# Part of the expert down-weight loads issued from ScalarE's DMA queue instead of SyncE's

**Profiler page.** How to read it: one execution, slowest core, us unless ns; L and a number is a source line. 1 busy time by engine, 2 the same in 40 slices (tenths; PEclk the granted TensorE clock), 3 DMA queues, 4 the chain that set the end, 5 groups by cost and what they waited for, 6 DMA issues and landing times.

```text
span 904.3 us, 10140 instructions
## 1 busy us (share of the span) xinstructions
PE 779.4 (86%) x4008; PEld 387.6 (43%) x4008; DVE 409.9 (45%) x911; ACT 176.6 (20%) x441; POOL 49.4 (5%) x99
## 2 busy tenths in 40 slices
PE   5999878999989985687799999899998998777676
PEld 4544344444455432233265544455445443333132
DVE  5979998713252110110079999982316211111011
ACT  4122324320111110010030342442002111110001
POOL 4300000400000000000030000000001000000000
PEclk9999999999999998898999999899999999898898
DMA  9723122089579999999992242204993999999995
GB/s 356 302 93 133 55 93 94 1 345 425 215 287 430 427 428 421 428 427 427 424 409 103 93 187 93 94 1 158 424 393 140 368 428 427 427 425 428 428 421 227
DMA packets 25475, 259.63 MB, mean 287 GB/s; under 512 B 3152, under 2 KB 3408, under 8 KB 5840
## 3 DMA queue, kind: packets, MB, share of 16 engines
q1 hardware_dynamic: 25136, 258.85, 69.4%
q10 hardware_dynamic: 288, 0.07, 0.0%
HBM read 257.86 MB, written 1.05 MB: 286 GB/s over the span
## 4 chain that ended last, share of the span: by engine, by line
PE 49%; DMA 26%; DVE 19%; issue 4%; ACT 1%; SPq 1%; ACTq 0%; DVEq 0%
DMA arena<-in_w_gate_up 17%; PE psum L1529 15%; PE psum L1919 7%; PE psum L1854 6%; DMA ringB<-in_w_down 5%; DMA hT<-in_w_down 4%; PE psum L1908 4%; PE psum L1743 3%; PE psum L1934 3%; DVE arena L1197 2%; PE psum L1564 2%; PE psum L1943 2%; DVE arena L1216 2%; DVE arena L1208 1%; DVE arena L1209 1%
## 5 line engine op out<-in xcount | busy, mean ns | idle before, releaser
L1529 PE MATMUL psum<-ringA,hT 128*128 128x512 f32 (+1 forms) x384 | 153.6, 557 | 0.8 <-issue 0.8
L1919 PE MATMUL psum<-ringA,arena 128*32 128x512 f32 x640 | 89.4, 711 | 42.3 <-DMA ringA<-in_w_gate_up 40.9
L1529 PEld LDWEIGHTS psum<-ringA,hT 128*128 128x128 f32 x384 | 70.3, 194 | 78.4 <-issue 78.4
L1443 DVE SCALAR_TENSOR_TENSOR arena<-arena,psum 128x256 f32<-128x256 f32 x16 | 6.7, 421 | 198.1 <-ACT arena L952 198.1
L1529 PE MATMUL psum<-ringA,arena 128*128 128x512 f32 (+1 forms) x176 | 72.3, 567 | 1.4 <-ACT arena L777 1.2
L1919 PEld LDWEIGHTS psum<-ringA,arena 128*32 128x32 f32 x640 | 25.6, 127 | 104.9 <-issue 104.9
L1908 PE MATMUL psum<-arena 128*128 128x128 f32 x512 | 62.5, 282 | 6.8 <-issue 4.1
L1908 PEld LDWEIGHTS psum<-arena 128*128 128x128 f32 x512 | 60.0, 196 | 19.6 <-issue 19.6
L1919 PE MATMUL psum<-arena 128*32 128x512 f32 x384 | 46.6, 628 | 18.7 <-DMA arena<-in_w_gate_up 16.3
L1854 PE MATMUL psum<-ringA,hT 128*128 128x512 f32 x128 | 56.7, 596 | 1.7 <-ACT hT L929 1.2
L1943 PE MATMUL psum<-arena 128*128 128x512 f32 x112 | 50.5, 594 | 0.0
(11 more groups left out here) (236 smaller groups left out, 942.8 us busy)
## 6 DMA issues: line engine op xcount, KB each, us to landing
ringA<-in_w_gate_up SPq DMA_DIRECT2D x40, 2048.0 KB, 24.8
arena<-in_w_gate_up SPq DMA_DIRECT2D x24, 2048.0 KB, 24.6
ringA<-in_w_mixing SPq DMA_DIRECT2D x43, 1024.0 KB, 9.3
ringB<-in_w_down SPq DMA_DIRECT2D x14, 2048.0 KB, 26.1
arena<-in_w_down SPq DMA_DIRECT2D x6, 2048.0 KB, 29.6
ssm_w<-in_w_down SPq DMA_DIRECT2D x6, 1024.0 KB, 31.6
hT<-in_w_down SPq DMA_DIRECT2D x6, 1024.0 KB, 33.6
arena<-in_w_down SPq DMA_DIRECT2D x6, 1024.0 KB, 35.7
```

What stands on the lines that cost most here:

```text
L1529: last = mm(dst, lhs(c), rhs(c), start=c == 0, stop=c == n - 1, **kw)
L1919: last = mm(psum[e * SLOT:(e + 1) * SLOT, par, :], gathered[:, c0 + c, e * SLOT:(e + 1) * SLOT], unit[:, e, :, c, :], start=c0 + c == 0, s ...
```

**Old kernel.**

| what | value |
| --- | --- |
| time, median of 3 runs | 905.45 us (903.73 to 907.41) |
| profiled execution's own time | 906.14 us |
| its span | 904.3 us |
| PE (TensorE matmul) busy | 779.4 us, 86% |
| DVE / ACT / POOL busy | 409.9 / 176.6 / 49.4 us |
| granted TensorE clock, mean | 0.956 |
| HBM read | 257.86 MB |
| hardware DMA queue of SyncE (q1) | 258.85 MB, 69.4% of 16 engines' span |
| chain that ended last | PE 49%, DMA 26%, DVE 19%, issue 4% |
| DMA arena<-in_w_gate_up in that chain | 17% |
| DMA ringB<-in_w_down / hT<-in_w_down in it | 5% / 4% |

**Reference program.**

```python
def hier_moe(h, w_router_group, w_router_expert, w_exp_gate, w_exp_up, w_exp_down):
    t = h.reshape(-1, d)                      # 256 tokens x 1024
    ...                                       # top-1 group, top-2 experts in it -> combine (256 x 32)
    out = jnp.zeros((n_tok, d), jnp.float32)
    for e in range(N_EXPERTS):                # 32 experts, D_EXPERT = 256
        hidden = jax.nn.silu(t @ w_exp_gate[e]) * (t @ w_exp_up[e])
        out = out + (hidden @ w_exp_down[e]).astype(jnp.float32) * combine[:, e:e + 1]
    return out.astype(h.dtype).reshape(bsz, seq, d)

def reference(x, ...):
    for l in range(DEPTH):                    # DEPTH = 2
        ...                                   # norm, mixer, residual
        h = rmsnorm(x, norm_ffn_g[l])
        x = x + hier_moe(h, ...)
    return x
```

**Patch.** Units are numbered from 0. The down loads of units 5 to 13 leave SyncE's program and are issued by ScalarE, which now also holds a DMA queue: two after each `down_lo(p)`, units 2p + 5 and 2p + 6, as long as they are below 14 (so units 5 and 6 after p = 0, and 13 alone after p = 4). Each waits for the same release of its buffer as before. SyncE keeps units 0 to 4, all gate/up units, and down units 14 and 15, which come behind all gate/up units as before. Sizes, buffers and computation stay as they are.

```diff
--- before.py
+++ after.py
@@ -598,9 +598,8 @@
                     if n == NUNIT - 4:
                         load_gate_up(n + 2)
                         load_gate_up(n + 3)
-                    if n > 4:
-                        load_down(n)
-                    load_down(n + 1)
+                for n in (NUNIT - 2, NUNIT - 1):
+                    load_down(n)
 
                 def reload(i, quad):
                     sp.wait_ge(more_free[l], i + 1)
@@ -959,6 +958,19 @@
                     act.wait_ge(down_psum, upto(l, down_psum, p + 1 if p < NQUAD - 1 else NQUAD + 3))
                     act.activation(down[:, 0:512], bank(2), ACT.Copy).then_inc(down_sbuf_lo, 1)
 
+                def load_down(n):
+
+                    k, rows = n % UNITS_B, w_down[l * NQUAD + n // 2, n % 2]
+                    act.wait_ge(down_free[k], use_b(l, n))
+                    if k < 2:
+                        act.dma_start(ringB[:, 2 * k:2 * k + 2, :].rearrange("p s n -> p (s n)"), rows).then_inc(down_loaded[k], 16)
+                    elif k == 2:
+                        act.dma_start(fourth_down, rows).then_inc(down_loaded[k], 16)
+                    else:
+                        for i in range(2):
+                            dst = (last_down, fifth_down)[k - 3][i]
+                            act.dma_start(dst[:, 0:2 * D], rows[:, 2 * i * D:2 * (i + 1) * D]).then_inc(down_loaded[k], 16)
+
                 gathered_out(0)
                 for p in range(NQUAD):
                     if p < NQUAD - 1:
@@ -968,6 +980,9 @@
                     if p == NQUAD - 2:
                         gate_tanh(p + 1, (p + 1) % 2)
                     down_lo(p)
+                    for n in (2 * p + UNITS_B, 2 * p + UNITS_B + 1):
+                        if n < NUNIT - 2:
+                            load_down(n)
                     if p == 2:
                         many = crowded(act, l)
```

**Forecast.** The prediction took the mixture-of-experts stage to be bound by its weight transfers. Longer TensorE tails, about +3.6 us in layer 0 and +3.9 in layer 1, gave 905.45 + 7.5 = 913 us, 80% range 908 to 919.

**Effect.** New time over old: 1.0168, so slower.

The changed kernel took 921.67 us (median of 4 runs, 917.21 to 922.43) against 904.61 us for the kernel before (903.73 to 907.41): ratio 1.0168, 95% interval 1.014 to 1.0195. The forecast was 913 us with a range of 908 to 919.

What follows compares the result with a forecast made beforehand.

Steps and rivals of the forecast that it cites:

- the stage is bound by transfers, whichever queue asks: Mixture-of-experts stage: every slice moves 409 to 430 GB/s, so a layer's last byte lands when the total has been carried.
- two down units pass ahead of the last gate/up units: End of each expert stage: down 12 and 13 land first, last gate/up about 9.8 us later; about +3.6 and +3.9 us.
- this is a matter of order and not of the queue: Expert stages: the change moves the order of landing, and with it the TensorE work left behind the last bytes.
- the sum ends with the two tails: Whole kernel: the longer ends of both layers' expert stages add 7.5 us to 905.45, giving 913 us.
- idleness might make it more: Last gate/up unit: possibly more than 913 us, as one such unit took 6.52 us instead of 3.64 behind 6.17 idle.

**Why the prediction was right in direction and less than half the size.**

**That the stage is bound by transfers, whichever queue asks: right.** Most whole slices showed 424 to 430 GB/s with one queue and with two, the lowest 409 with one and 419 with two. With units 5 to 11 on ScalarE's queue and only units 12 and 13 put back the kernel took 905.72 us against 906.27, although TensorE then waited up to 13.4 us for the second gate/up unit of a pair.

**That two down units pass ahead of the last gate/up units and lengthen the tail by 3.6 us in layer 0 and 3.9 in layer 1: right, but for when they are asked for.** The forecast put the last gate/up unit 9.8 us later, where down 13 had landed, with its own matmuls and both halves of the held-back down product still to do. Without the 2.8 us that the run had lost ahead of the stage it came 9.7 us later. The expert stages grew by 3.6 us (195.2 to 198.8) and 4.3 us (194.6 to 198.9). With the collision described below taken away, the kernel took 914.06 us, 7.8 us over the kernel before; the sum had said 7.5. (With the 3.49 us that half the down product took in layer 1, its term is 3.8 and not 3.9.) The forecast had ScalarE ask for down 12 and 13 early in the seventh quad, which began at 417 us; it asked at about 362 and 395 us, when the fifth and the sixth quad began. This does not change the sum, as the two units pass ahead in either case.

**That this is a matter of order and not of the queue: right.** With all loads on SyncE and down units 12 and 13 merely issued ahead of gate/up 14 and 15, the kernel took 922.85 us, near the change's 921.67, and the last gate/up unit of layer 0 came 179.3 us after the stage's first matmul, against 179.2 in the change and 169.5 before. The two totals are not made up alike: with one queue the expert stages grew by 5.0 and 5.9 us and the mixer by 3.9.

**That the sum ends with the two tails, 905.45 + 7.5 = 913 us: wrong, and this is the step that failed.** It added the lateness of layer 0's end once and took the mixer behind it as unchanged. But the mixer of layer 1 has work that is released by other events than the end of layer 0. GpSimd's seven operations for the output matrix C start when a load lands, at 465.8 us before and 468.4 after: that load is behind the same bytes in both kernels. VectorE's norm chain starts when the last scatter is done, at 460.9 before and 467.2 after. So the chain moved by 6.3 us and GpSimd by 2.7, and the 3.6 us between them, the longer tail, put the chain into GpSimd's work: six of its operations, on two values per partition, took 0.98 to 1.19 us, where each takes 0.17 us, and the chain with the u tile behind it (the first input of the state-space branch) took 11.6 us (467.2 to 478.8) instead of 4.7 (460.9 to 465.5). TensorE waits for that chain, so all 6.9 us were on the path. With GpSimd held back until the first u tile was made, the changed kernel took 914.06 us, 7.6 less than without. The same wait in the kernel before left its time as it was (906.87 against 906.27 us), and did not bind in its trace, as GpSimd started there behind the u tile anyway.

So the main cause of the measured +17 us (921.67 against 904.61) is that down units 12 and 13 of each layer are transferred before gate/up 14 and 15: about 7.8 us through the longer TensorE tail of the two layers, and about 7.6 us through a collision of VectorE and GpSimd that the longer tail of layer 0 sets off in layer 1. These two shares are measured against the 906.27 us that the kernel before took in the runs of the experiments; the remaining 1.7 us are the difference between its two medians and lie within its scatter, 900.4 to 908.4 us.

**That idleness might make it more, as a gate/up unit took 6.52 us instead of 3.64 behind 6.17 us of idleness: not in the changed kernel.** The mean granted clock fell from 0.956 to 0.936, and to 0.940 in the kernel with units 12 and 13 put back, which lost no time. The clock's two levels are 1.2 and 2.4 GHz. In the changed kernel a gate/up unit behind a wait of 4.40 us took 6.32 us at a granted clock of 0.57, mostly the lower level; in the middle of the stage such units (5.5 to 6.6 us) cost nothing, as the next transfer was still on its way. The last unit, which is in the tail, ran at 1.00, the upper level, in 3.64 us. With the same order on one queue it did add up: the last unit took 5.00 us in layer 0, at 0.72 behind a wait of 3.33 us, and 5.26 us in layer 1.

The Trainium skill, "SBUF — State Buffer", section "SBUF: two separate sides", says that a GpSimd operation and a VectorE operation that has two inputs in SBUF, or runs in a mode that uses two ports, share one port pair under an exclusive lock held for the whole instruction, so that the loser is blocked. The trace agrees: VectorE's tiny operations took as long as one GpSimd operation (about 1.0 us of 4.06 us for four), and one between two of GpSimd's took its usual 0.17 us.

**What to carry to other kernels.**

In a stage bound by transfers such a change does not move the last byte, but the order of landing decides how much compute stands behind it: let the operands with the longest chain of work behind them land first. A load that is made early because its buffer is free takes its bandwidth from the loads that the compute engine is waiting for; in this kernel that was harmless in the middle of the stage, where TensorE waited up to 13.4 us and nothing was lost, and was paid at its end. When a shift of a few microseconds is forecast, look in the next stage for engines that are released by something else, a load above all, and check what they will then run beside.

**What the runs showed that was not expected.**

The chain of 128x2 operations was by far the most exposed to GpSimd: it grew from 0.17 to about 1.0 us an operation, six times, while 128x512 operations of VectorE beside the same GpSimd work took 1.42 and 1.75 us instead of 0.69 (L1208 and L1209 in the kernel before, at 470.0 and 471.4 us against 480.9 and 481.5) and cost nothing there, as TensorE was not waiting for them. In the kernel before GpSimd began only 0.2 us after the u tile was ready (465.76 against 465.54), and 0.8 us after it in the kernel with units 12 and 13 put back (469.0 against 468.3); how often that gap closes by chance was not measured.
